# Second norm of a decoder block: turn x1 times its root by channel group, apply scale and shift as columns in the PSUM bank

**Profiler page.** How to read it: one execution, slowest core, us unless ns; L and a number is a source line. 1 busy time by engine, 2 the same in 40 slices (tenths; PEclk the granted TensorE clock), 3 DMA queues, 4 the chain that set the end, 5 groups by cost and what they waited for, 6 DMA issues and landing times. The chain is left out here.

```text
span 1814.9 us, 27462 instructions
## 1 busy us (share of the span) xinstructions
PE 1729.8 (95%) x8723; PEld 1528.0 (84%) x8723; DVE 1434.7 (79%) x2486; ACT 641.6 (35%) x882; POOL 898.9 (50%) x554
## 2 busy tenths in 40 slices
PE   2999999999869999999999999998999999999996
PEld 2887888778758899999999999998888888888884
DVE  5789999539454968999699999950788888888897
ACT  3333233352223333333444444432333333333333
POOL 1443445542223267777766666665244444444440
PEclk8999999999879999999999999998999999999998
DMA  7862322222212268778789999998999999999993
GB/s 311 305 239 79 119 93 93 70 70 105 70 47 93 87 209 272 272 246 277 265 256 332 341 339 336 339 345 283 318 351 349 359 348 354 358 355 349 355 380 146
DMA packets 314673, 449.94 MB, mean 248 GB/s; under 512 B 16344, under 2 KB 229592, under 8 KB 313597
## 3 DMA queue, kind: packets, MB, share of 16 engines
q1 hardware_dynamic: 276560, 311.48, 50.1%
q0 software_dynamic: 36864, 134.23, 21.1%
q10 hardware_dynamic: 1198, 3.61, 0.5%
HBM read 396.83 MB, written 52.43 MB: 248 GB/s over the span
## 5 line engine op out<-in xcount | busy, mean ns | idle before, releaser
L805 ACT ACTIVATE tile_hi<-tile_raw 128x1024 fp32r<-128x1024 f32 x256 | 271.3, 1060 | 708.5 <-PE ps L893 700.0
L532 POOL TENSOR_TENSOR tile_lo<-tile_raw,tile_hi 128x1024 fp32r<-128x1024 f32 x128 | 306.7, 2397 | 193.6 <-ACT tile_hi L805 193.2
L503 POOL TENSOR_TENSOR w_lo<-w_raw,w_hi 128x2048 fp32r<-128x2048 f32 x43 | 202.1, 4702 | 376.3 <-ACT w_hi L632 376.3
L891 PE MATMUL ps<-hT_hi,tile_hi 128*128 128x384 f32 x1024 | 349.3, 341 | 10.1 <-POOL tile_lo L532 9.0
L893 PE MATMUL ps<-hT_hi,tile_lo 128*128 128x384 f32 x1024 | 344.0, 336 | 0.0
L892 PE MATMUL ps<-hT_lo,tile_hi 128*128 128x384 f32 x1024 | 343.8, 336 | 0.0
L539 POOL DMA_INDIRECT gathered<-in_peer_v,expert_v x128 | 209.9, 1640 | 269.9 <-DVE ps L1582 236.4
L891 PE MATMUL ps<-tile_hi,wt_hi 128*128 128x512 f32 x768 | 299.6, 390 | 0.2 <-DVE wt_lo L1568 0.2
L893 PE MATMUL ps<-tile_hi,wt_lo 128*128 128x512 f32 x768 | 298.8, 389 | 0.0
L892 PE MATMUL ps<-tile_lo,wt_hi 128*128 128x512 f32 x768 | 298.8, 389 | 0.0
L1587 DVE TENSOR_TENSOR tile_lo<-tile_raw,tile_hi 128x1024 fp32r<-128x1024 f32 x128 | 156.8, 1225 | 82.1 <-ACT tile_hi L805 82.1
(11 more groups left out here) (222 smaller groups left out, 2814.0 us busy)
## 6 DMA issues: line engine op xcount, KB each, us to landing
tile_raw<-in_peer_uT SPq DMA_DIRECT2D x128, 512.0 KB, 5.2
tile_raw<-in_peer_v SPq DMA_DIRECT2D x128, 512.0 KB, 7.4
w_raw<-in_w_in SPq DMA_DIRECT2D x28, 1024.0 KB, 5.0
acts_dram<-acts SPq DMA_DIRECT2D x128, 192.0 KB, 3.7
routes_dram<-stage SPq DMA_DIRECT2D x48, 512.0 KB, 6.6
acts_in<-acts_dram SPq DMA_DIRECT2D x128, 192.0 KB, 7.1
routes_in<-routes_dram SPq DMA_DIRECT2D x64, 384.0 KB, 7.1
ada_q<-in_w_ada SPq DMA_DIRECT2D x32, 512.0 KB, 8.3
```

Of the source, the lines that this page charges most:

```text
L503: pool.tensor_tensor(w_lo[:, u % SLOTS], w_raw[:, u % SLOTS], w_hi[:, u % SLOTS].bitcast(F32), ALU.subtract).then_inc(w_low, 1)
L532: pool.tensor_tensor(by_k(tile_lo[:, raw % 2]), tile_raw[raw], by_k(tile_hi[:, raw % 2].bitcast(F32)), ALU.subtract).then_inc(tile_low, 1)
L805: act.activation(by_k(tile_hi[:, raw % 2]), tile_raw[raw], ACT.Copy).then_inc(tile_high, 1)
L891: pe.matmul(dst, sh, mh, start=start, stop=False)
```

**Timings so far.**

| | before |
|---|---|
| median of three runs | 1818.15 us (1817.33 to 1822.92) |
| the profiled execution | 1816.67 us, span 1814.9 us |
| TensorE busy | 1729.8 us (95%) |
| VectorE busy | 1434.7 us (79%) |
| ScalarE busy | 641.6 us (35%) |
| GpSimd busy | 898.9 us (50%) |
| mean granted TensorE clock | 0.979 |

**Reference program.**

```python
x = x + g1 * hybrid_mixer(h, ...)                      # x1, (512 tokens, 1024 channels)
h = rms_norm(x, norm_ffn_gain) * (1.0 + sc2) + sh2     # the second norm: one scale and one shift per channel
...
def peer_ffn(h, w_q, subkeys1, subkeys2, expert_u, expert_v):
    qv = (hb @ w_q).reshape(128, 8, 256)               # queries, then scores against two sets of 128 keys
    s1 = einsum('thd,nd->thn', qv[..., :128], subkeys1)
    s2 = einsum('thd,nd->thn', qv[..., 128:], subkeys2)
    ...                                                # top 16 of each, top 16 of the sums, softmax
    act = gelu(einsum('thkd,td->thk', expert_u[eidx], hb))
    return einsum('thk,thkd->td', wts * act, expert_v[eidx])
x = x + g2 * peer_ffn(h, ...)
return rms_norm(x, final_norm_gain)
```

**Modification.** The two passes over a block are replaced by one, x1 times its root (a column of one value per token). TensorE turns the result by channel group k: a job is now one group of all four token blocks, so that channels lie on the partitions of its bank, and VectorE applies scale and shift there in place, as columns. The columns come from the modulation rows by a write to DRAM and a read back, issued while the output projection runs. The groups 0 to 3 are turned ahead of the first query unit, one block at a time; the groups 4 to 7 are turned within it, one behind each of its four output blocks. Then the high and the low part are made as before, by group. The last token block, which is also wanted with tokens on the partitions, gets its scale and shift rows afterwards.

```diff
--- before.py
+++ after.py
@@ -232,6 +232,7 @@
         ones = place("ones", [P, P])
         colsT = place("colsT", [P, KD, NCOL])
         sh_col, sc_col = place("sh_col", [P, KD]), place("sc_col", [P, KD])
+        mod_col = place("mod_col", [P, 2, KD])
         skT = place("skT", [P, 2, NKEYS])
         cond = place("cond", [P, KD])
         pos_i = place("pos_i", [P, NB], I32)
@@ -260,6 +261,7 @@
         inv_freq = tab[:, 2 * HP + P:NT - P]
         iota = tab[:, NT - P:NT]
 
+        mod_dram = nc.dram_tensor("mod_dram", [2, D], F32, kind="Internal").ap()
         acts_dram = nc.dram_tensor("acts_dram", [TILES, P, TD], F32, kind="Internal").ap()
         routes_dram = nc.dram_tensor("routes_dram", [HALVES, P, NKEYS, HALF], F32, kind="Internal").ap()
         ps = ctx.enter_context(nc.psum_tensor("ps", [P, 8, NC], F32))
@@ -311,6 +313,8 @@
             sem(n) for n in ("heads_found", "index_copied", "dots_done", "dots_gelu"))
         wt_ready, wt_high, wt_low = sem("wt_ready"), sem("wt_high"), sem("wt_low")
         out_ready, out_written = sem("out_ready"), sem("out_written")
+        mod_cols_out, mod_cols_in, h2_scaled, h2_row_ready = (
+            sem(n) for n in ("mod_cols_out", "mod_cols_in", "h2_scaled", "h2_row_ready"))
         block_summed = sem("block_summed")
 
 
@@ -415,6 +419,12 @@
                 weight_unit(u)
                 if u == 2 * CH["v", 1]:
                     sp.dma_start(row, ret_gn_gain[0].partition_broadcast(P)).then_inc(row_in, 16)
+                if u == 2 * CH["out", 0] + 3:
+                    sp.wait_ge(row_used, 1)
+                    sp.dma_start(mod_dram, mod[0:1, SHIFT2:SCALE2 + 1]).then_inc(mod_cols_out, 16)
+                    sp.wait_ge(mod_cols_out, 16)
+                    sp.dma_start(mod_col, mod_dram.rearrange("a (k p) -> p a k", p=P),
+                                 allow_slow_non_contiguous=True).then_inc(mod_cols_in, 16)
                 if u == 2 * CH["pw", 1] + 3:
                     job_is_ready(sp, "ret", RET_HEADS - 1, 1)
                     sp.dma_start(x1, x[0].rearrange("(b p) d -> p b d", p=P)).then_inc(x_again, 16)
@@ -757,22 +767,12 @@
             def x1_root(b):
                 square_root(3 + RET_HEADS + b, n_s[:, b:b + 1], n_v[:, b:b + 1])
 
-            def h2_high(b):
-                for half in range(2):
-                    transposed_high("h2T", hT_hi, 2 * b + half)
-
-            x1_square(0)
-            x1_root(0)
-            x1_square(1)
-            x1_root(1)
-            x1_square(2)
-            h2_high(0)
-            x1_root(2)
-            x1_square(3)
-            h2_high(1)
-            x1_root(3)
-            h2_high(2)
-            h2_high(3)
+            for b in range(NB):
+                x1_square(b)
+                x1_root(b)
+            for k in range(KD):
+                act.wait_ge(h2_scaled, k + 1)
+                act.activation(hT_hi[:, k], job_bank("h2T", k), ACT.Copy).then_inc(high_ready, 1)
 
             def query_copy(c):
 
@@ -830,6 +830,7 @@
                 tile_split(n, n, 0)
             score_copy(N_WQ - 1)
             act.wait_ge(scores_copied, 4 * N_WQ)
+            act.wait_ge(h2_row_ready, 1)
             act.activation(h2_kept, h2[:, ND], ACT.Copy).then_inc(h2_copied, 1)
             for j in range(RAW):
                 tile_step(0, j, first=j < 2)
@@ -907,12 +908,11 @@
                         pe.wait_ge(bank_free[i], ch)
                     if kind == "out" and n == 0:
                         job_is_read(pe, "mT", 2 * i + half)
-                    if kind == "query" and n == 0 and i == 0:
-                        for b in range(NB):
-                            job_is_read(pe, "h2T", 2 * b + half)
                     for k in range(HU):
                         if ch == 0 and i == 0:
                             pe.wait_ge(h_low, HU * half + k + 1)
+                        if kind == "query" and n == 0 and i == 0:
+                            job_is_read(pe, "h2T", HU * half + k)
                         if kind == "pw" and n == 0 and i == 0:
                             pe.wait_ge(y_low, HU * half + k + 1)
                         tok = (slice(None), HU * half + k, slice(i * P, (i + 1) * P) if tokens_stationary else slice(None))
@@ -922,8 +922,16 @@
                         mm = product3(ps[:, i], a, b, half == 0 and k == 0, half == 1 and k == HU - 1)
                     if half == 1:
                         mm.then_inc(bank_ready, 1)
-                if half == 0:
-                    mm.then_inc(half_done, 1)
+                    elif i == 3:
+                        mm.then_inc(half_done, 1)
+                    if kind == "query" and n == 0 and half == 0:
+                        job_may_start(pe, "h2T", HU + i)
+                        for b in range(NB):
+                            mm = h2_transpose(HU + i, b)
+                        mm.then_inc(job_ready, 1)
+
+            def h2_transpose(k, b):
+                return pe.transpose(job_bank("h2T", k)[:, b * P:(b + 1) * P], h2[:, b, k * P:(k + 1) * P], ident)
 
             def chunk(kind, n):
                 unit(2 * CH[kind, n])
@@ -1026,7 +1034,14 @@
             token_transposes("mT", conv_gate, lambda b, half: pe.wait_ge(merged, half * NB + b + 1))
             for n in range(2):
                 chunk("out", n)
-            token_transposes("h2T", h2, lambda b, half: pe.wait_ge(tokens_ready, NB + b + 1))
+            for b in range(NB):
+                pe.wait_ge(tokens_ready, NB + b + 1)
+                for k in range(HU):
+                    if b == 0:
+                        job_may_start(pe, "h2T", k)
+                    mm = h2_transpose(k, b)
+                    if b == NB - 1:
+                        mm.then_inc(job_ready, 1)
 
             def head_scores(c):
                 for i in range(4):
@@ -1364,37 +1379,45 @@
                 dve.tensor_scalar(n_v[:, one], n_s[:, one], 1.0 / D, EPS, ALU.mult, ALU.add).then_inc(var_ready, 1)
                 dve.wait_ge(var_ready, 3 + RET_HEADS + b)
 
-            def h2_block(b):
+            def x1_scaled(b):
                 one = slice(b, b + 1)
                 root_reciprocal(3 + RET_HEADS + b, n_v[:, one], n_s[:, one], n_y[:, one], n_t[:, one])
-                st.do(dve.scalar_tensor_tensor(out=h2[:, b], in0=x1[:, b], scalar=n_y[:, one], in1=mod[:, SCALE2],
-                                               op0=ALU.mult, op1=ALU.mult))
-                dve.tensor_tensor(h2[:, b], h2[:, b], mod[:, SHIFT2], ALU.add).then_inc(tokens_ready, 1)
-
-            def h2_low(b):
-                for half in range(2):
-                    transposed_low("h2T", 2 * b + half, 2 * NB)
+                dve.tensor_scalar(h2[:, b], x1[:, b], n_y[:, one], None, ALU.mult).then_inc(tokens_ready, 1)
+
+            def h2_full(k):
+                job_is_ready(dve, "h2T", k)
+                bank = job_bank("h2T", k)
+                dve.tensor_scalar(bank, bank, mod_col[:, 1, k:k + 1], mod_col[:, 0, k:k + 1],
+                                  ALU.mult, ALU.add).then_inc(h2_scaled, 1)
+
+            def h2_low(k):
+                dve.wait_ge(high_ready, 2 * NB + k + 1)
+                dve.tensor_tensor(hT_lo[:, k], job_bank("h2T", k), hT_hi[:, k].bitcast(F32),
+                                  ALU.subtract).then_inc(job_freed("h2T", k), 1)
 
             dve.wait_ge(x_again, 16)
             dve.wait_ge(row_used, 1)
             for b in range(NB):
                 x1_part(0, b)
             x1_part(1, 0)
-            x1_part(1, 1)
-            x1_variance(0)
-            x1_part(1, 2)
-            h2_block(0)
-            x1_variance(1)
-            x1_part(1, 3)
-            h2_block(1)
-            x1_variance(2)
-            h2_low(0)
-            h2_block(2)
-            x1_variance(3)
-            h2_low(1)
-            h2_block(3)
-            h2_low(2)
-            h2_low(3)
+            for b in range(1, NB):
+                x1_part(1, b)
+                x1_variance(b - 1)
+                x1_scaled(b - 1)
+            x1_variance(NB - 1)
+            x1_scaled(NB - 1)
+            dve.wait_ge(mod_cols_in, 16)
+            h2_full(0)
+            for k in range(1, KD):
+                if k >= HU:
+                    h2_low(k - 1)
+                    h2_full(k)
+                else:
+                    h2_full(k)
+                    h2_low(k - 1)
+            h2_low(KD - 1)
+            st.do(dve.tensor_tensor(h2[:, ND], h2[:, ND], mod[:, SCALE2], ALU.mult))
+            dve.tensor_tensor(h2[:, ND], h2[:, ND], mod[:, SHIFT2], ALU.add).then_inc(h2_row_ready, 1)
 
             grid = [P, NB, TOPK, TOPK]
```

**Predicted.** TensorE, busy for 95% of the span, was taken as the bound, with VectorE setting its hole before the queries. Net gain 7.1 - 3.2 - 0.8 - 0.5 = 2.6 us gave 1815.5 us, range 1811.8 to 1819.6 us.

**Outcome.** Change in run time: -0.36%.

| | before | with the change |
|---|---|---|
| median | 1817.93 us (10 runs, 1816.10 to 1822.92) | 1810.82 us (10 runs, 1809.34 to 1817.30) |
| the profiled execution | 1816.67 us, span 1814.9 us | 1810.54 us, span 1808.7 us |
| mean granted TensorE clock | 0.979 | 0.983 |

The ratio is 0.9964, with a 95% interval of 0.9954 to 0.9975: 0.36% or 6.5 us faster; the medians differ by 7.1 us.

What follows compares the result with a forecast made beforehand.

Steps and rivals of the forecast that it cites:

- the hole: TensorE before the first query matmul at 532.17 us: 13.4 us of h2 waits, 0.65 us low part, 7.9 us transposes; VectorE sets its length.
- the size of the gain: Whole kernel: net 2.6 us, 0.14%; faster by over 0.3% had chance 0.10, within 0.3% 0.86, slower 0.04.
- two passes of 1.29 and 1.23 us become one of 0.75 us: VectorE ahead of the queries: about 1.8 us saved in each of four blocks, last block ready near 521.5 instead of 529.5 us.
- the first output block of the query unit ends 7.1 us earlier: First query unit: its 12 matmuls, most still at half clock, end at about 529.3 us instead of 536.4 us.
- The scale and shift in the bank: VectorE behind the last block: with high and low parts, eight operations of 0.69 us; first group ready about 524.5, fourth 528 us.
- 16 transposes inside the unit give back 3.2 us: First query unit: 0.25 us each in the old rows, somewhat less at full clock, costing 3.2 us.
- the second unit is held 0.8 us for the last group: Second query unit: the last group's scale, high and low part hold it for about 0.8 us.
- a later rise of the clock costs 0.5 us: TensorE in the query stage: a later rise of its clock may cost 0.5 us.
- the gain is the shift of the query stage alone: From the queries to the end TensorE is nearly without a gap, so the change is worth only that stage's shift.
- the strongest danger: Column read of 2,048 separate values arrives after 522 us or delays query weights on its queue, costing 10 us net.
- The 1826 us given for this case: Whole-kernel time forecast if the column read is slow or delays the query weights, put at 10 us net cost.

**Why the prediction was right about the hole and wrong about the size of the gain.**

The main cause of the gain is the shorter VectorE chain in front of the query projection: one scalar pass over a token block instead of a pass with the scale row and a pass with the shift row. With the turning by channel group and its second half inside the unit kept, but scale and shift put back as rows, TensorE waited 15.5 us for h2 instead of 8.3 us. The query stage, from the last weight split ahead of the queries to the last scores, took 130.9 instead of 124.9 us, and the kernel was at 1815.85 us beside 1817.12 us before (ratio 1.0000, 0.9990 to 1.0009).

Of the 7.1 us between the medians (1817.93 and 1810.82 us), 4.8 us arise in that stage by the trace, where 2.6 us was forecast, and about 2 us in the expert stage much later, where nothing was forecast. (The two traced executions are 6.2 us apart: 4.8 us in the query stage, 1.9 us in the expert stage and 0.5 us behind it, less 1.0 us that the change's was late ahead of the queries.) There TensorE has two waits of 2.4 and 4.2 us for GpSimd, and its granted clock fell to 1.2 GHz for about 10 us in the trace before and for 3.4 and 6.7 us in two traces of the change. From the end of the first of these waits to the value stage it took 43.4 us before, 41.1 and 41.9 us with the change, and 39.6 and 39.8 us with the two waits filled by spare matmuls in either kernel, at 2.4 GHz throughout. So the fall cost some 3.8 us before and 1.3 to 2.1 us with the change. The medians say the same, less sharply: the kernel before gained 3.9 us by the filling (1817.54 to 1813.67 us), the change 2.0 us (1810.13 to 1808.15 us, not clear of noise), and 5.5 us remain between the two filled kernels.

Point by point:

- That the hole ahead of the queries is set by VectorE, and that two passes of 1.29 and 1.23 us become one of 0.75 us: right. The single pass took 0.75 us. The Trainium skill, "VectorE: DVE Perf Modes", section "The perf-mode tier table", lists float32 tensor_scalar from SBUF at two results a cycle and tensor_tensor at one. The trace agrees in direction: 1024 columns take 0.75 us as a scalar pass and 1.23 us as a tensor_tensor, 1.6 times as long.
- That the first output block of the query unit ends 7.1 us earlier: right. It ended 24.8 us behind the last weight split (530.16 - 505.36), where before the 13th matmul of the unit began 32.0 us behind it (536.38 - 504.35), 7.2 us earlier. The scale and shift in the bank took 0.81 us instead of 0.69 us an operation, but from the end of the last pass (522.35 us) to the first query matmul (525.31 us) it was 3.0 us, as forecast.
- That 16 transposes inside the unit give back 3.2 us: the first term that was mis-sized. They were priced at 0.20 us each, from 0.25 us at half clock. Inside the unit they run at full clock and cost 0.48 us a set of four (3.20 us from one set to the next, less 2.72 us for an output block of 12 matmuls), 0.12 us each: 1.9 us in all. Forty more of them added 4.0 us, 0.10 us each.
- That the second unit is held 0.8 us for the last group: it waited 0.19 us. That a later rise of the clock costs 0.5 us: no such cost was seen behind the first output block, whose end already holds the matmuls at half clock. So the sum in this stage should have been 7.2 - 1.9 - 0.2 = 5.1 us, and 4.8 us is what the trace shows; 2.6 us was forecast.
- That the gain is the shift of the query stage alone, as TensorE is nearly without a gap behind it: wrong. This put at nothing the fall of TensorE's clock in the expert stage, which cost about 2 us less with the change. With the 4.8 us of the query stage alone the time would have been about 1813.1 us, within the range; the further 2 us took it below 1811.8 us.
- That the strongest danger is the read of 2,048 separate values for the columns: it didn't come. The read was issued at 483.86 us and landed in 2.9 us, 36 us before its first use, and the query weights behind it on the queue were issued 10.9 us behind the load before them, as without it. The 1826 us given for this case is 10 us above the forecast; 10 us net above the kernel before would be 1828 us.
- The half of the turning that moved into the unit brought nothing measurable in the query stage. With all eight groups turned ahead it took 125.0 us against 124.9 us, and the kernel 1812.89 us.

What stays open: why the clock fell for a shorter time with the change. An earlier arrival in the expert stage doesn't order the traces. Delayed by 4.0 us, with the scores copied at 632.91 us, the change showed the 10 us at 1.2 GHz of before (634.05 us), but with rows put back (635.32 us) and with all groups turned ahead (633.36 us) it was 6.7 us, as in the second trace of the change (629.79 us). With one or two traces of each kernel, part or all of the difference can be chance from execution to execution; the interval of the gain in the kernel's time, 4.5 to 8.4 us by the ratio, has the 4.8 us of the query stage alone in it. From the first weighted tile to the end, the change and its variants took 0.1 to 1.2 us less than the kernel before, too; no run here isolates that.

**What to carry to other kernels.**

Where tensors are turned anyway, put scale and shift by channel on the side on which they are columns, and leave only the value per token on the other: a pass with two row operands is then off the chain. Price work that moves into a busy stretch at the full clock, not by rows from a hole. And where TensorE waits some microseconds for another engine, look at the granted clock behind the wait: here a matmul stream that computes nothing, put into two waits of 2.4 and 4.2 us, brought 3.9 us in the kernel before.

**What the runs showed of the hardware that was not expected.**

- Two waits of 2.4 and 4.2 us, with TensorE nearly always busy around them, went with about 10 us at 1.2 GHz in the execution before, 3.4 and 6.7 us in two executions of the changed kernel, and none where the waits were filled. The Trainium skill, "TensorE: Matmul & The Clock Gate", section "Part 1: The HAM clock gate (the "warmup" mystery)", says that the monitor behind this is free-running and isn't reset when a kernel starts; that the length differs between two executions of one kernel agrees with it, but no run here isolates it.
- An operation on one column can be held for microseconds: VectorE's product of two 128x1 tensors, usually 0.16 us, took 2.94 us at 509.03 us with the change, while GpSimd's subtraction of 4.6 us (507.35 to 511.95 us), which reads SBUF, ran. The Trainium skill, "SBUF — State Buffer", section "SBUF: two separate sides", has GpSimd and a VectorE operation with two SBUF inputs exclude each other on a shared port pair for a whole instruction; the trace agrees, as the product ends 0.02 us behind the subtraction. The subtraction, from GpSimd's timeline:

```profile
507.35 4.60 POOL L513 TENSOR_TENSOR w_lo<-w_raw,w_hi 128x2048 fp32r<-128x2048 f32 x1 [6.31 <-ACT w_hi L642]
```

- The same float32 transposes cost half as much within a busy stream: 0.48 us a set of four at 2.4 GHz, against 1.97 us for eight in the hole before, at 1.2 GHz.
